# Input projections of a decoder block: gate stores in halves, keys transposed with a column of ones, another order on VectorE, first modulation in two halves

### Which function is being tuned?

```python
mod = c_act @ ada_w[l] + ada_b[l]
shift1, scale1, gate1, shift2, scale2, gate2 = [m[:, None, :] for m in jnp.split(mod, 6, axis=-1)]

h = rms_norm(x, norm1_g[l]) * (1 + scale1) + shift1
z = h @ w_in[l]
q, k, v, p, g_attn, g_pool = jnp.split(z, split_at, axis=-1)
q = rms_norm(heads(q), q_norm_g[l])
k = rms_norm(heads(k), k_norm_g[l])
attn = moba_attention(q, k, heads(v), rel_bias)    # picks blocks by the mean of 256 keys
...
merged = (jax.nn.sigmoid(g_attn) * (attn @ w_branch_attn[l])
          + jax.nn.sigmoid(g_pool) * (pool @ w_branch_pool[l]))
x = x + gate1 * (merged @ w_out[l])
...
x = x + gate2 * ((jax.nn.silu(u_g) * u_v) @ w_down[l])
```

### Which lines change?

The gates' output tile is stored in two halves of 8 of its 16 rows, each with a semaphore of its own. A key tile is multiplied by the identity with a column of ones (129 columns), which gives the transposed keys and their sum in one matmul per head pair, in banks 4 and 5 as f32; ScalarE keeps the sums in SBUF, and the ring takes bank 6 in place of 5. On VectorE the modulation of the next tile and the scaling of a later one come ahead of the norm multiply. The first modulation is loaded, accumulated and summed in two halves of its columns, and x and w_in are loaded later.

```diff
-        RING = (1, 2, 5, 3)
+        RING = (1, 2, 6, 3)
...
+        def sync_gates(e, sl, half):
+            e.wait_ge(sg_s, sg_no[sl, 8 * half + 6] + 1)
+            e.dma_start(out=SGS_v[:, 8 * half:8 * half + 8, sl * 256:(sl + 1) * 256], in_=sgst[:, 8 * half:8 * half + 8]).then_inc(sgs_out[half], 16)
...
         def sync_proj(e):
             e.dma_start(out=cT, in_=cT_d).then_inc(cT_in, 16)
-            for kt in range(8):
-                e.dma_start(out=adaw[kt], in_=adaw_v[kt, :, 0:2048]).then_inc(adaw_in[kt], 16)
...
-                if kt >= 4:
-                    sync_x(e, kt - 4)
-            for pos in range(4, 7):
+            for i in range(16):
+                half, kt = i // 8, i % 8
+                e.dma_start(out=adaw[kt][:, half * 1024:(half + 1) * 1024], in_=adaw_v[kt, :, half * 1024:(half + 1) * 1024]).then_inc((adaw2_in if half else adaw_in)[kt], 16)
...
+                if i in (8, 14, 15):
+                    sync_x(e, (8, 14, 15).index(i))
+            for pos in range(3, 7):
                 sync_x(e, pos)
...
-        def tensor_mod(e):
-            e.wait_ge(mod0_s, 8)
-            for ct in range(16):
+        def tensor_mod(e, half):
+            e.wait_ge(mod0_s, 8 * half + 8)
+            for ct in range(8 * half, 8 * half + 8):
...
             if kind == "k":
-                wt = order[pos]
                 for hp in range(4):
-                    e.matmul(psum[:, 6 * 512 + hp * 64 + wt: 6 * 512 + hp * 64 + wt + 1], lhsT=src[:, hp * 128:(hp + 1) * 128], rhs=onesb[:, 0:1],
-                             start=True, stop=True)
-            for hp in range(4):
-                tr = e.transpose(bank16(4)[:, hp * 128:(hp + 1) * 128], src[:, hp * 128:(hp + 1) * 128], ident_bf)
+                    tr = e.matmul(bank(4 + hp // 2, 129, off=hp % 2 * 129), lhsT=src[:, hp * 128:(hp + 1) * 128], rhs=idones[:, 0:129],
+                                  start=True, stop=True)
+            else:
+                for hp in range(4):
+                    tr = e.transpose(bank16(4)[:, hp * 128:(hp + 1) * 128], src[:, hp * 128:(hp + 1) * 128], ident_bf)
...
             e.wait_ge(ident_s, 1)
+            tensor_mod(e, 0)
             tensor_tr_h(e, 0)
-            tensor_mod(e)
+            tensor_mod(e, 1)
...
-            e.activation(out=Kst[gk_][:, :, tlk * 128:(tlk + 1) * 128], in_=bank16(4, 512).rearrange("p (h t) -> p h t", t=128),
+            kv = psum[:, 4 * 512:6 * 512].rearrange("p (b x) -> p b x", b=2)[:, :, 0:258].rearrange("p b (two t) -> p b two t", t=129)
+            e.copy(ksum[:, :, wt].rearrange("p (b two) -> p b two", two=2), kv[:, :, :, 128])
+            e.activation(out=Kst[gk_][:, :, tlk * 128:(tlk + 1) * 128].rearrange("p (b two) t -> p b two t", two=2), in_=kv[:, :, :, 0:128],
                          func=AF.Copy, scale=gkcol).then_inc(ct_s, 1)
...
-            if gt == 0 and sl >= 1:
-                e.wait_ge(sgs_out, 16 * sl)
+            if gt % 8 == 0 and sl >= 1:
+                e.wait_ge(sgs_out[gt // 8], 16 * sl)
...
             for pos in range(NPOS + 1):
+                if pos + 1 < NPOS:
+                    vector_hT(e, pos + 1)
+                if pos + 3 < NPOS:
+                    vector_xscale(e, pos + 3)
                 if pos >= 1:
                     if has_q(pos - 1):
                         vector_nmul(e, "q", pos - 1)
                     else:
                         vector_nmul(e, "k", pos - 1)
-                if pos + 1 < NPOS:
-                    vector_hT(e, pos + 1)
-                if pos + 3 < NPOS:
-                    vector_xscale(e, pos + 3)
...
         def gpsimd_mod(e):
-            for i in range(2):
-                e.dma_start(out=Wkv[:, :, i * 512:(i + 1) * 512], in_=win_v[:, :, 512 + i * 512:1024 + i * 512]).then_inc(Wkv_in[i], 16)
-            e.wait_ge(const_s, 5)
+            e.wait_ge(const_s, 6)
...
+            e.wait_ge(mod0_s, 9)
+            e.dma_start(out=Wkv[:, :, 0:512], in_=win_v[:, :, 512:1024]).then_inc(Wkv_in[0], 16)
+            gpsimd_xrs(e, 0)
+            e.wait_ge(mod0_s, 14)
+            e.dma_start(out=Wkv[:, :, 512:1024], in_=win_v[:, :, 1024:1536]).then_inc(Wkv_in[1], 16)
```

More of the change, by code:

```diff
@@ L104, in build_nc @@
         G = Alloc(0, 2.5)
-        ident_bf = G([128], BF16)
+        idones = G([130], BF16)
+        ident_bf = idones[:, 0:128]
         onesm = G([128], F32)
@@ L131, in build_nc @@
         gm = GM([17], F32)
+        ksum = GM([4, 64], F32)
         PA = Alloc(26.5, 44.5)
@@ L313, in build_nc @@
         adaw_in = [sem("adaw_in_then_x1_out%d" % i) for i in range(8)]
+        adaw2_in = [sem("adaw2_in_then_xT_in%d" % i) for i in range(8)]
         Wkv_in = [sem("Wkv_in%d" % i) for i in range(2)]
@@ L326, in build_nc @@
         k1_in = [sem("onehot_in%d" % i) for i in range(2)]
-        qsth_out, sgs_out, sgsh_out = sem("qsth_out"), sem("sgs_out"), sem("sgsh_out")
+        qsth_out, sgsh_out = sem("qsth_out"), sem("sgsh_out")
+        sgs_out = [sem("sgs_out%d" % i) for i in range(2)]
         def hT_of(pos):
@@ L343, in sync_x @@
             e.dma_start(out=xt[pos % 4], in_=xw_v[wt] if wt < 64 else xh_d[wt - 64]).then_inc(xt_in[pos % 4], 16)
+        def sync_gates(e, sl, half):
+            e.wait_ge(sg_s, sg_no[sl, 8 * half + 6] + 1)
+            e.dma_start(out=SGS_v[:, 8 * half:8 * half + 8, sl * 256:(sl + 1) * 256], in_=sgst[:, 8 * half:8 * half + 8]).then_inc(sgs_out[half], 16)
         def sync_proj(e):
             e.dma_start(out=cT, in_=cT_d).then_inc(cT_in, 16)
-            for kt in range(8):
-                e.dma_start(out=adaw[kt], in_=adaw_v[kt, :, 0:2048]).then_inc(adaw_in[kt], 16)
-                if kt == 1:
+            for i in range(16):
+                half, kt = i // 8, i % 8
+                e.dma_start(out=adaw[kt][:, half * 1024:(half + 1) * 1024], in_=adaw_v[kt, :, half * 1024:(half + 1) * 1024]).then_inc((adaw2_in if half else adaw_in)[kt], 16)
+                if i == 2:
                     e.dma_start(out=g1c, in_=g1c_d).then_inc(g1c_in, 16)
@@ L362, in sync_proj @@
                 if pos == 2:
-                    e.wait_ge(mod0_s, 8)
+                    e.wait_ge(mod0_s, 16)
                     e.wait_ge(ident_s, 1)
@@ L389, in sync_proj @@
                             e.dma_start(out=SGS_v[:, :, 2048:2064], in_=sgsh).then_inc(sgsh_out, 16)
-                        elif gt == 14:
-                            e.wait_ge(sg_s, sg_no[sl, 14] + 1)
-                            e.dma_start(out=SGS_v[:, :, sl * 256:(sl + 1) * 256], in_=sgst).then_inc(sgs_out, 16)
+                        elif gt % 8 == 6:
+                            sync_gates(e, sl, gt // 8)
         def sync_gate_tail(e):
             for sl, gt in gate_tail:
-                if gt == 14:
-                    e.wait_ge(sg_s, sg_no[sl, 14] + 1)
-                    e.dma_start(out=SGS_v[:, :, sl * 256:(sl + 1) * 256], in_=sgst).then_inc(sgs_out, 16)
-        def tensor_mod(e):
-            e.wait_ge(mod0_s, 8)
-            for ct in range(16):
+                if gt % 8 == 6:
+                    sync_gates(e, sl, gt // 8)
+        def tensor_mod(e, half):
+            e.wait_ge(mod0_s, 8 * half + 8)
+            for ct in range(8 * half, 8 * half + 8):
                 mm = e.matmul(bank(5, 1, off=ct), lhsT=aacc0[:, ct * 128:(ct + 1) * 128], rhs=onesm[:, 0:1], start=True, stop=True)
@@ L604, in vector_mod @@
             e.memset(onesb, 1.0).then_inc(const_s, 1)
+            e.memset(idones[:, 128:130], 1.0).then_inc(const_s, 1)
             e.memset(negh, -0.5).then_inc(const_s, 1)
@@ L609, in vector_mod @@
             e.wait_ge(cact_s, 1)
-            for kt in range(8):
-                e.wait_ge(adaw_in[kt], 16)
+            for i in range(16):
+                half, kt = i // 8, i % 8
+                ac, aw = aacc0[:, half * 1024:(half + 1) * 1024], adaw[kt][:, half * 1024:(half + 1) * 1024]
+                e.wait_ge((adaw2_in if half else adaw_in)[kt], 16)
                 if kt == 0:
-                    e.tensor_scalar(out=aacc0, in0=adaw[0], scalar1=cact[:, 0:1], scalar2=None, op0=ALU.mult).then_inc(mod0_s, 1)
+                    e.tensor_scalar(out=ac, in0=aw, scalar1=cact[:, 0:1], scalar2=None, op0=ALU.mult).then_inc(mod0_s, 1)
                 else:
[L615 to L618, removed]
+                    e.wait_ge(mod0_s, i)
+                    e.scalar_tensor_tensor(out=ac, in0=aw, scalar=cact[:, kt:kt + 1], in1=ac, op0=ALU.mult, op1=ALU.add).then_inc(mod0_s, 1)
+                if i == 14:
+                    vector_xscale(e, 0)
+            vector_xscale(e, 1)
             vector_xscale(e, 2)
-            e.wait_ge(modmm_s, 1)
+            e.wait_ge(modmm_s, 2)
             e.wait_ge(ada1c_in, 16)
@@ L698, in gpsimd_mod @@
         def gpsimd_mod(e):
-            for i in range(2):
-                e.dma_start(out=Wkv[:, :, i * 512:(i + 1) * 512], in_=win_v[:, :, 512 + i * 512:1024 + i * 512]).then_inc(Wkv_in[i], 16)
-            e.wait_ge(const_s, 5)
```

(31 more changed lines are left out.)

### What does the profiler show before the change?

How to read it: one execution, slowest core, us unless ns; L and a number is a source line. 1 busy time by engine, 2 the same in 40 slices (tenths; PEclk the granted TensorE clock), 3 DMA queues, 4 the chain that set the end, 5 groups by cost and what they waited for, 6 DMA issues and landing times.

```text
span 1851.6 us, 38049 instructions; the slowest of 8 cores (1834.9 to 1851.6 us)
## 1 busy us (share of the span) xinstructions
PE 1655.4 (89%) x13888; PEld 1178.2 (64%) x13982; DVE 960.8 (52%) x1770; ACT 1024.4 (55%) x1157; POOL 602.5 (33%) x545
## 2 busy tenths in 40 slices
PE   0689889889886799999999999988879999999999
PEld 0445545545554588778777887754447888886444
DVE  3565545545553444544454444234667888886111
ACT  0345445445443498989999899842345555553000
POOL 0344334334333203518448000023223444442000
PEclk9999889999898799999999999999999999999999
DMA  9983444443534503215134022634573544452342
GB/s 248 181 180 105 120 115 121 124 104 106 135 103 94 155 2 115 63 43 143 47 98 120 2 54 56 129 104 116 155 150 41 63 59 52 55 66 61 111 114 91
DMA packets 163757, 185.21 MB, mean 100 GB/s; under 512 B 64180, under 2 KB 126132, under 8 KB 160824
## 3 DMA queue, kind: packets, MB, share of 16 engines
q1 hardware_dynamic: 104088, 152.75, 29.4%
q0 software_dynamic: 59488, 30.02, 13.3%
HBM read 168.59 MB, written 44.14 MB: 115 GB/s over the span
## 4 chain that ended last, share of the span: by engine, by line
PE 61%; DVE 14%; POOL 7%; issue 7%; DMA 6%; ACT 4%; SPq 1%; DVEq 0%; POOLq 0%; ACTq 0%
PE psum L1610 16%; PE psum L944 13%; PE psum L980 12%; PE psum L1645 8%; POOL arena L726 6%; DVE arena L647 6%; DMA SGS<-arena 3%; PE psum L1345 2%; DVE arena L655 2%; ACT arena L1053 2%; DMA arena<-ada_w 2%; DVE arena L633 2%; PE psum L1386 2%; PE psum L431 2%; PE psum L1388 1%
## 5 line engine op out<-in xcount | busy, mean ns | idle before, releaser
L1053 ACT ACTIVATE arena<-psum 128x1536 bf16<-128x1536 f32 (+1 forms) x392 | 528.2, 1434 | 52.2 <-PE psum L944 20.4
L944 PE MATMUL psum<-arena 96*128 96x256 bf16 (+1 forms) x2304 | 313.7, 272 | 11.8 <-ACT arena L1053 9.4
L1610 PE MATMUL psum<-arena 128*128 128x258 bf16 x2816 | 313.9, 274 | 8.3 <-ACT arena L1407 5.2
L980 PE MATMUL psum<-arena 128*128 128x256 bf16 (+1 forms) x2304 | 314.9, 272 | 4.0 <-issue 2.7
L441 PE MATMUL psum<-arena 128*128 128x512 bf16 x1250 | 297.3, 386 | 18.8 <-DVE arena L647 8.6
L1610 PEld LDWEIGHTS psum<-arena 128*128 128x128 bf16 x2816 | 275.9, 98 | 45.6 <-issue 8.6
L944 PEld LDWEIGHTS psum<-arena 96*128 96x128 bf16 x2304 | 203.3, 97 | 85.5 <-issue 52.3
L980 PEld LDWEIGHTS psum<-arena 128*128 128x128 bf16 x2304 | 221.1, 98 | 34.3 <-issue 6.3
L441 PEld LDWEIGHTS psum<-arena 128*128 128x128 bf16 x1312 | 126.2, 99 | 165.4 <-issue 37.4
L1656 ACT ACTIVATE arena<-psum,arena 128x512 f32<-128x512 f32 x176 | 136.3, 776 | 142.3 <-PE psum L1610 142.2
L1103 DVE RECIPROCAL arena<-psum 64x256 f32<-64x256 f32 (+1 forms) x72 | 114.4, 1588 | 86.3 <-PE psum L980 85.5
(11 more groups left out here) (138 smaller groups left out, 1676.0 us busy)
## 6 DMA issues: line engine op xcount, KB each, us to landing
arena<-xw SPq DMA_DIRECT2D x64, 512.0 KB, 4.3
arena<-ada_w SPq DMA_DIRECT2D x32, 512.0 KB, 3.9
arena<-wup POOLq DMA_DIRECT2D x44, 256.0 KB, 5.2
arena<-ada_w SPq DMA_DIRECT2D x8, 1024.0 KB, 24.3
arena<-w_in POOLq DMA_DIRECT2D x8, 1024.0 KB, 44.5
VS<-arena SPq DMA_DIRECT2D x16, 512.0 KB, 5.5
KS<-arena SPq DMA_DIRECT2D x16, 512.0 KB, 5.3
SGS<-arena SPq DMA_DIRECT2D x8, 1024.0 KB, 9.8
```

What stands on the lines that cost most here:

```text
L944: mm = e.matmul(bank(3 * sp + i, nq, off=o), lhsT=Kaug[hb_][0:96, kt * 128:(kt + 1) * 128], rhs=Qaug[hb_][0:96, s * 256 + q0:s * 256 + q0 ...
L980: mm = e.matmul(bank(out_bank(slot), nq, off=q0), lhsT=Vaug[hb_][:, 2 * n + ktl, :], rhs=pf[:, 512 * i + o:512 * i + o + nq], start=first ...
L1053: e.activation(out=pf[:, lo:n], in_=psum[:, sp * 1536 + lo:sp * 1536 + n], func=AF.Exp).then_inc(ex_s, 1)
L1610: mm = e.matmul(bank(step_pair[j] * 2 + i, 258), lhsT=W[:, k, which * 128:(which + 1) * 128], rhs=h2T[:, k, 2 * st_ + i, :], start=k == 0, ...
```

### How long did it take before?

| | us |
|---|---|
| time, median of 3 | 1851.18 (1848.64 to 1851.74) |
| profiled execution | 1853.12 |
| its span on the slowest core | 1851.6 |
| PE busy over the span | 1655.4 |
| ACT busy | 1024.4 |
| DVE busy | 960.8 |
| POOL busy | 602.5 |

### Did it help?

The edit cost 5.0% of the run time.

The changed kernel takes 1943.41 us (median; 1941.18 to 1944.75), the kernel before 1851.46 us in the same session: ratio 1.0499, 95% interval 1.0483 to 1.0514. It is 92 us slower, where +31 us was predicted.

What follows compares the result with a forecast made beforehand. VectorE's loop was taken to bound plain projection tiles at 6.28 us (TensorE about 6.0). The terms 96 - 39 - 12 - 12 - 2 = +31 us gave 1882 us, 8 times in 10 between 1855 and 1905.

Steps and rivals of the forecast that it cites:

- The stall: Projection tiles: v starts at 4.2 us, not 2.2, awaiting k's bank; 58 tiles lose about 1.65 us each, +96 us.
- The failed step: Projection tiles with gates: the tile takes about 7.9 us, with v starting at 4.2 us and 3.7 us of work behind.
- the waits behind the store: TensorE at L453: 34.7 us of waiting for the whole-row gate store goes, with about 4 us of clock; -39 us.
- the end: End of the projection stage: gains 1 or 2 us, entered in the sum as -2 us.
- the eight tiles without gates: First eight projection tiles: the bank is no limit there and the shorter VectorE loop counts, about -12 us.
- The beginning: Kernel start: x and w_in stop competing with ada_w, half of 7.0 us of modulation matmuls done early; about -12 us.
- The other side: Projection tiles: late multiply doesn't reach TensorE, tiles run at 6.0 us, about 1775 us; faster by over 0.2% had 0.15.

### Why was the prediction right on the side and wrong on the size?

**The main cause of the slowdown.** VectorE's new order puts the modulation and scaling ahead of the norm multiply. The multiply is what gives back the PSUM bank of k, and in a ring of four banks v of the next tile takes that bank. So TensorE idles about 1.97 us in nearly every tile with gates, 110.0 us in all, and with these gaps its clock falls to 1.2 GHz for part of most tiles. With only the multiply put first again the changed kernel took 1807.06 us in place of 1943.41, so the order costs 136 us. With the order kept and a fifth bank in the ring it took 1788 us. Either repair brings the mean granted clock of the gated stretch from 0.89 to 0.99; before the change it was 0.95.

**The stall was predicted almost exactly.** v was to start 4.2 us into the tile; it starts at 4.31. The tile was to take 7.9 us; at full clock it takes 8.00. The terms of that sum hold as well: transposes 0.7 (measured 0.80), modulation 2.01 (2.02), scaling 0.65 (0.66), multiply 0.84 (0.83).

**The failed step: every tile was priced at full clock.** The prediction said that a tile takes about 7.9 us, and gave the new gaps no clock cost; it had credited 4 us of regained clock for TensorE's long waits behind the gate store. The trace has the 7.9 us only where the clock stays up. In 26 of the 42 plain tiles with gates, 8 of 12 own tiles (the core's own tokens, with q and p besides; the last two were not counted) and both halo tiles (q and p alone), TensorE ran at 1.2 GHz for a while behind a gap. In one plain tile against the next, both with the same gap, eight matmuls of v take 2.53 against 1.89 us, the gates 2.77 against 1.91, and the tile 9.68 against 8.00, so 1.68 us more. 36 such tiles x 1.68 = 60 us, an estimate. The prediction had the gated stretch at 96 (the stall) - 39 (the waits behind the store) - 2 (the end) = +55 us. 55 + 60 = 115, and the measured difference is 108 us. The remaining 7 us go the other way, among them that own tiles at full clock lost 0.9 to 1.6 us and not 1.65. The comparison of two runs says the same: the order was priced at 96 - 12 = 84 us (the stall, less the gain of the eight tiles without gates) and costs 136, 52 more.

There was a hint of it in the profile of before. In four of its stretches of 50 us that hold one store wait of about 7 us each, the granted clock was 0.90 to 0.93, as in this one:

```profile
400.00:450.00 50.00, 41.51 (x302) 25.78 (x307) 25.44 (x69) 24.21 (x44) 18.10 (x28) 0.93 0.46 116
```

No row of before showed what a gap of 2 us in every tile would do. The Trainium skill, on its page TensorE: Matmul & The Clock Gate, in Part 1: The HAM clock gate, says that "the default state is throttled, and activity releases the throttle", with 1.2 GHz and 2.4 GHz as the two states. The trace agrees in that the clock is lower with the gaps (0.89) than without them (0.99). Of two tiles with the same 1.97 us gap, though, one had a clock of 0.82 and the other 1.00.

**The gate store in halves was right in size, and the stall would have removed most of the same wait.** With the multiply first, halves against a whole store are worth 41 us, close to the predicted 39. But the kernel before with only the new order also lost its store waits (2.8 us of TensorE's 34.7 are left), because tiles of 8 to 10 us leave the store more time. The 39 us could still be added to the 96, because the 96 were counted from a tile without a store wait (6.28 us) and the waits are gone either way. What the halves bring by themselves beside the new order is small: all other parts of the change together gain about 10 us there.

**The beginning was priced too high.** Predicted were 12 us for the modulation and 12 for the eight tiles without gates, 24 together; measured are 18 by the end of the eighth tile. The modulation came 15.2 us sooner. But w_in, now asked for later, made v of the first tile wait 6.49 us, and the seven tiles behind it took 42 us in place of 50, 8 less. With the multiply first the same seven tiles take 48 us, and all that is left of the change beside the halves is about 6 us.

**The other side.** The case in which the delay of the multiply doesn't reach TensorE was priced at 1775 us. The kernel with a fifth bank makes it real, with tiles of 6.05 us and 1788 us.

### What carries over to other kernels?

Before moving an instruction that gives back a buffer, count in the ring which later group needs that buffer and when it wants to start. Filling an engine's idle time is worth nothing if the release moves behind the filler; one more buffer turned the same order from a loss of 5% into a gain of 3.5%. Don't price a short idle gap of TensorE that recurs in every tile at its own length alone: look at the granted clock behind it. Here a gap of 1.97 us made tiles of 9.68 us out of 6.05, 3.6 us more. A gain seen as a wait in the old trace is counted against the tiles of the new one, which may hide it already.

### What did the runs show of the hardware?

A gap of 1.97 us in TensorE's work once per tile of 8 to 10 us went with a stretch at 1.2 GHz in 36 of 56 tiles: the mean granted clock is 0.89 over 570 us, with plain tiles of 9.68 us (clock 0.82) beside ones of 8.00 us (1.00) whose gap is equal. Without the gap, at 6.05 us per tile, the clock is 0.99 over 414 us of the same work. The clock goes with the gaps in four kernels. It is 0.89 in the changed kernel and in the one before with the new order alone (110.0 and 106.9 us of gaps). It is 0.99 with the multiply first, which leaves 19 us in 45 gaps, and with a fifth bank, which leaves 3 us. Which tile falls to 1.2 GHz and which doesn't, and whether it is the length of the gap or how often it comes, was not settled.
